# Every eighth slot's up rows added to x by VectorE in the first three stages

### What is the reference?

```python
def peer_ffn(h, w_query, sub_keys, expert_down, expert_up):
    ...
    # per token: 8 heads x 16 experts, found by product keys; g is a softmax of their scores
    def chunk(args):
        xc, ic, gc = args
        u = expert_down[ic]
        a = jax.nn.gelu(jnp.einsum('cd,chkd->chk', xc, u).astype(jnp.float32), approximate=False)
        w = (gc * a).astype(xc.dtype)
        return jnp.einsum('chk,chkd->cd', w, expert_up[ic])
...
    for l in range(DEPTH):
        h = rms_norm(x, attn_norm[l])
        ...                       # x = x + mixer(h, ...)
        h = rms_norm(x, ffn_norm[l])
        x = x + peer_ffn(h, peer_w_query[l], peer_sub_keys[l], peer_down[l], peer_up[l])
    return x
```

### What was edited?

In stages 0, 1 and 2, slots 13, 21, ... 117 (14 a stage, 42 in all) get no diagonal and no products. VectorE multiplies the up row by the slot's weight and adds x in one operation of 1024 columns, written to x. It does so in its step of that slot, ahead of the dot of 7 slots later. The gather that reuses the ring slot waits for VectorE's count there. The diagonals' buffers are numbered over the remaining slots. The step "cl" waits for both counts.

```diff
--- before.py
+++ after.py
@@ -64,6 +64,10 @@
 LAST = FOURS - 4
 BATCHES = [(n, n + BATCH) for n in range(0, FOURS, BATCH)] + [(FOURS, FOURS + 2)] + [(n, n + 1) for n in range(FOURS + 2, TOTAL)]
 BATCH_OF = {n: b for b, (first, end) in enumerate(BATCHES) for n in range(first, end)}
+
+
+SUMMED = [SLOTS * s + k for s in range(3) for k in range(13, SLOTS - 8, 8)]
+SUMMED_BY = {n: sum(1 for m in SUMMED if m < n) for n in range(TOTAL + 1)}
 
 C_ID, C_M0, C_TRI, C_ONES, C_M1, C_COS, C_SIN, C_IOTA, C_EPS, C_GC, C_END = (
     0, 128, 384, 512, 640, 896, 912, 928, 944, 945, 977)
@@ -472,7 +476,7 @@
         rows_in = [sem(f"rows_in{i}") for i in range(RING)]
         dots_done, gelu_done, w_ready = sem("dots_done"), sem("gelu_done"), sem("w_ready")
         diag_ready, up_done = sem("diag_ready"), sem("up_done")
-        half_sum = sem("half_sum")
+        half_sum, summed = sem("half_sum"), sem("summed")
         x_ready, out_written = sem("x_ready"), sem("out_written")
         end_ready = [sem("end_ready0"), sem("end_ready1")]
 
@@ -523,6 +527,13 @@
             if s == 0 and g in (0, 4):
                 return (0, 2) if g == 0 else (2, 4)
             return 4 * g, 4 * g + 4
+
+        def wait_taken(eng, n):
+
+            if n in SUMMED:
+                eng.wait_ge(summed, SUMMED_BY[n] + 1)
+            else:
+                eng.wait_ge(up_done, n - SUMMED_BY[n] + 1)
 
         def last_user(use):
             return {kept: user for user, kept in KEPT.items()}.get(use, use)
@@ -599,7 +610,7 @@
                 elif n == 8 or n % TK == 0:
                     pool.wait_ge(ids_ready, n // TK + 1)
                 if n >= RING:
-                    pool.wait_ge(up_done, n - RING + 1)
+                    wait_taken(pool, n - RING)
                 else:
                     wait_place(pool, final[n // 2], 0)
                 pool.indirect_dma_start(
@@ -746,9 +757,10 @@
             def diag(n):
                 if n == BATCHES[BATCH_OF[n]][0]:
                     act.wait_ge(w_ready, BATCH_OF[n] + 1)
-                if n >= DIAGS:
-                    act.wait_ge(up_done, n - DIAGS + 1)
-                nc.scalar.activation(diags[:, n % DIAGS, :], ident, ACT.Copy,
+                i = n - SUMMED_BY[n]
+                if i >= DIAGS:
+                    act.wait_ge(up_done, i - DIAGS + 1)
+                nc.scalar.activation(diags[:, i % DIAGS, :], ident, ACT.Copy,
                                      scale=w_now[:, n % DOTS:n % DOTS + 1]).then_inc(diag_ready, 1)
 
             act.dma_start(ident, consts[:, C_ID:C_ID + P]).then_inc(ident_in, 16)
@@ -762,7 +774,8 @@
             for step in SCHEDULE:
                 if step[0] == "slot":
                     n = step[1]
-                    diag(n + 1)
+                    if n + 1 not in SUMMED:
+                        diag(n + 1)
                     if (n + 3) % BATCH == 0 and n + 3 < FOURS:
                         gelu((n + 3) // BATCH)
                 elif step[0] == "gelu":
@@ -771,7 +784,7 @@
                     diag(step[1])
                 elif step[0] in ON_ACT:
                     phase(*step)
-            act.wait_ge(up_done, TOTAL)
+            wait_taken(act, TOTAL - 1)
             nc.scalar.copy(x[:, 1, CW:2 * CW], pairs[1][1][:, :]).then_inc(end_ready[1], 1)
 
         @block.tensor
@@ -919,9 +932,10 @@
                             mm.wait_evacuated(pe, ("out", s, c))
                             nc.tensor.matmul(pairs[s % 2][c][:, :], ident, x[:, 1, CW * c:CW * c + CW],
                                              start=True, stop=False, skip_group_check=True)
-                pe.wait_ge(diag_ready, n + 1)
+                i = n - SUMMED_BY[n]
+                pe.wait_ge(diag_ready, i + 1)
                 for c in range(2):
-                    ins = nc.tensor.matmul(pairs[s % 2][c][:, :], diags[:, n % DIAGS, :],
+                    ins = nc.tensor.matmul(pairs[s % 2][c][:, :], diags[:, i % DIAGS, :],
                                            rows[:, n % RING, D + CW * c:D + CW * c + CW],
                                            start=(j == 0 and s < 3), stop=(j == SLOTS - 1), skip_group_check=True)
                     if n == TOTAL - 1 and c == 0:
@@ -931,7 +945,8 @@
             pe.wait_ge(ident_in, 16)
             for step in SCHEDULE:
                 if step[0] in ("slot", "up"):
-                    up(step[1])
+                    if step[1] not in SUMMED:
+                        up(step[1])
                 elif step[0] in ON_PE:
                     phase(*step)
 
@@ -1182,7 +1197,8 @@
                     dve.wait_ge(half_sum, 1)
                     nc.vector.tensor_copy(x[:, 1, 0:CW], pairs[1][0][:, :]).then_inc(end_ready[0], 1)
                 elif name == "cl":
-                    dve.wait_ge(up_done, SLOTS * (s + 1))
+                    wait_taken(dve, SLOTS * (s + 1) - 1)
+                    dve.wait_ge(summed, SUMMED_BY[SLOTS * (s + 1)])
                     for c in range(2):
                         xc = x[:, t, CW * c:CW * c + CW]
                         nc.vector.tensor_tensor(xc, xc, pairs[s % 2][c][:, :], ALU.add).then_inc(x_ready, 1)
@@ -1193,6 +1209,14 @@
                 dve.wait_ge(gelu_done, b + 1)
                 nc.vector.tensor_tensor(w_now[:, a:a + end - first], gelus[:, a:a + end - first], gates[:, first:end],
                                         ALU.mult).then_inc(w_ready, 1)
+
+            def add(n):
+                t = n // SLOTS % 2
+                dve.wait_ge(w_ready, BATCH_OF[n] + 1)
+                if SUMMED_BY[n]:
+                    dve.wait_ge(summed, SUMMED_BY[n])
+                nc.vector.scalar_tensor_tensor(x[:, t, :], rows[:, n % RING, D:2 * D], w_now[:, n % DOTS:n % DOTS + 1], x[:, t, :],
+                                               ALU.mult, ALU.add).then_inc(summed, 1)
 
             def dot(m):
                 dve.wait_ge(rows_in[m % RING], 16 * (m // RING + 1))
@@ -1206,6 +1230,8 @@
                     n = step[1]
                     if (n + 2) % BATCH == 0 and n + 2 < FOURS:
                         weigh((n + 2) // BATCH)
+                    if n in SUMMED:
+                        add(n)
                     dot(n + LEAD)
                 elif step[0] == "dot":
                     dot(step[1])
```

### Where does the old version spend its time?

One profiled execution on the slowest core, in us unless ns is written; L12 is line 12 of the kernel. 1 busy time (PEld: TensorE's weight loads), 2 busy tenths in 40 slices (PEclk: granted clock), 3 DMA queues, 4 the chain that ended last, 5 costly groups with the idle time before them and its releaser, 6 DMA issues.

```text
span 1549.8 us, 12340 instructions
## 1 busy us (share of the span) xinstructions
PE 1328.8 (86%) x3486; PEld 605.5 (39%) x3486; DVE 1023.9 (66%) x2687; ACT 489.6 (32%) x1185; POOL 566.6 (37%) x516
## 2 busy tenths in 40 slices
PE   8889988999887796999797788899799878777777
PEld 3554433554342343444343344354343323222233
DVE  2227787786457776887547777887547777777554
ACT  2422424551222323552222234453212222232112
POOL 0003333343244333343334343344234445444441
PEclk9989999999899999999999999899999999999999
DMA  9707999999999999999999999999999999999996
GB/s 385 285 0 311 418 419 419 365 418 419 419 420 420 419 419 398 391 418 418 395 421 420 420 420 418 392 395 399 420 419 419 420 419 421 419 420 419 421 419 281
DMA packets 84035, 609.73 MB, mean 393 GB/s; under 512 B 9728, under 2 KB 10112, under 8 KB 11648
## 3 DMA queue, kind: packets, MB, share of 16 engines
q0 software_dynamic: 73728, 536.90, 84.5%
q1 hardware_dynamic: 9376, 71.34, 11.3%
q10 hardware_dynamic: 864, 0.71, 0.2%
HBM read 607.87 MB, written 1.05 MB: 393 GB/s over the span
## 4 chain that ended last, share of the span: by engine, by line
PE 48%; DMA 38%; DVE 9%; issue 3%; ACT 3%; POOL 0%; ACTq 0%; DVEq 0%; POOLq 0%
DMA rows<-experts,ids 37%; PE even L924 18%; PE mm L796 13%; PE odd L924 11%; DVE rows L1200 4%; PE mm L855 1%; PE tp L844 1%; ACT diags L751 1%; PE tp L906 1%; PE odd L873 1%; PE tp L863 1%; DMA cst<-consts 0%; PE tp L821 0%; DVE gate L1123 0%; PE tp L855 0%
## 5 line engine op out<-in xcount | busy, mean ns | idle before, releaser
L605 POOL DMA_INDIRECT rows<-experts,ids x512 | 566.4, 1106 | 959.9 <-PE even L924 430.9
L1200 DVE SCALAR_TENSOR_TENSOR rows<-rows,h_ffn 128x1024 f32<-128x1024 f32 x512 | 626.5, 1226 | 375.0 <-DMA rows<-experts,ids 371.2
L924 PE MATMUL odd<-rows,diags 128*128 128x512 f32 x1024 | 491.0, 619 | 103.6 <-ACT diags L751 103.3
L924 PE MATMUL even<-rows,diags 128*128 128x512 f32 x1024 | 498.3, 617 | 51.2 <-ACT diags L751 51.1
L924 PEld LDWEIGHTS odd<-rows,diags 128*128 128x128 f32 x1024 | 191.2, 195 | 367.6 <-issue 197.7
L924 PEld LDWEIGHTS even<-rows,diags 128*128 128x128 f32 x1024 | 192.4, 196 | 290.9 <-issue 206.2
L751 ACT ACTIVATE diags<-cst,w_now 128x128 f32<-128x128 f32 x512 | 183.5, 391 | 215.0 <-DVE w_now L1194 214.9
L744 ACT ACTIVATE gelus<-dots 128x4 f32<-128x4 f32 (+2 forms) x133 | 27.3, 205 | 494.7 <-DVE rows L1200 494.3
L796 PE MATMUL mm<-weights,act_t 128*128 128x512 f32 (+1 forms) x208 | 99.4, 569 | 3.4 <-DMA weights<-w_in 3.4
L796 PE MATMUL mm<-weights,h_ffn 128*128 128x512 f32 x176 | 88.9, 593 | 0.0
L744 ACT ACT_TABLE_LOAD x56 | 71.8, 1283 | 1.0
(11 more groups left out here) (141 smaller groups left out, 880.7 us busy)
## 6 DMA issues: line engine op xcount, KB each, us to landing
weights<-w_in SPq DMA_DIRECT2D x16, 1024.0 KB, 9.2
weights<-w_out SPq DMA_DIRECT2D x12, 1024.0 KB, 9.7
weights<-w_query SPq DMA_DIRECT2D x12, 1024.0 KB, 9.3
rows<-w_in SPq DMA_DIRECT2D x5, 2048.0 KB, 24.4
rows<-experts,ids POOLq DMA_INDIRECT x512, 15.2
rows<-w_out SPq DMA_DIRECT2D x2, 2048.0 KB, 29.8
rows<-w_query SPq DMA_DIRECT2D x2, 2048.0 KB, 29.1
rows<-w_in SPq DMA_DIRECT2D x2, 1024.0 KB, 8.7
```

Source lines behind the costliest of these rows:

```text
L605: pool.indirect_dma_start(out=rows[:, n % RING, :], out_offset=None, in_=experts, in_offset=bass.IndirectOffsetOnAxis(ap=ids[:, n:n + 1], ...
L924: ins = nc.tensor.matmul(pairs[s % 2][c][:, :], diags[:, n % DIAGS, :], rows[:, n % RING, D + CW * c:D + CW * c + CW], start=(j == 0 and s ...
L1200: nc.vector.scalar_tensor_tensor(part, part, 1.0, h_ffn[:, m // SLOTS % 2, :], ALU.mult, ALU.mult, accum_out=dots[:, m % DOTS:m % DOTS + 1 ...
```

### How fast was the old version?

| what | value |
|---|---|
| median of 3 runs | 1551.53 us (1550.9 to 1552.1) |
| profiled execution: its own time / its span | 1551.71 us / 1549.8 us |
| TensorE busy | 1328.8 us (86%) |
| VectorE busy | 1023.9 us (66%) |
| ScalarE busy | 489.6 us (32%) |
| GpSimd busy | 566.6 us (37%) |
| moved by DMA | 609.73 MB, mean 393 GB/s |

### Did it help?

The edit hardly moved the run time (-0.18%).

Over 20 executions of each, the changed kernel took 1548.99 us (median; 1546.45 to 1551.71) and the kernel before 1551.75 us (1548.04 to 1553.83). The ratio is 0.9982, with a 95% interval of 0.9975 to 0.9989: 2.8 us off, and 1.7 to 3.9 us by the interval. The profiled execution of the changed kernel took 1550.18 us, with a span of 1548.3 us. Of the 21 executions of the kernel before that were taken beside the last two experiments, one took 4776.87 us; it is in their median of 1551.09 us, but in no ratio.

What follows compares the result with a forecast made beforehand. It took gathers to bound the kernel mostly, TensorE some stretches; at most 12 us off TensorE there, half lost to VectorE's adds, left about 5 us off: 1547 us, 1540 to 1555 eight times in ten.

Steps and rivals of the forecast that it cites:

- moving work off TensorE buys nothing where the gathers bound the kernel: Stretches such as 426 to 465 us: DMA engines busy throughout at 420 GB/s, so relieving TensorE gains nothing.
- the gain comes from these tight stretches: Near 270 to 325, 640 to 690 and 981 to 1070 us: TensorE-bound, 9 to 10 of the 42 slots pass there.
- The size, 5 us: Whole kernel: at most 12 us off TensorE in the TensorE-bound stretches, half taken as lost, about 5 us off.
- A slot's products were priced at 2 x 0.62 us: TensorE's two products of each moved slot: 2 x 0.62 us, 52 us over 42 slots.
- Half of the gain was put down as lost to VectorE's added work: TensorE-bound stretches: VectorE takes 1.2 us more ahead of dots and attention's maxima, which feed TensorE; half the gain lost.
- the shortfall in the tight stretches, some 15 us: Bandwidth short of 420 GB/s: 5.2 us from 271 us, 2.4 and 2.0 from 1007, 2.7 each from 620 and 969.
- The strongest way to slower: Add behind the dot six slots later stalls in-order gather issue: 0.3 us per summed slot, 12 us, near 1559 us; slower 0.18.

Runs made afterwards that it cites:

- the last two experiments: Against the kernel before, 24, then all 96 of slots 32 to 63 in three stages left out of the sum: 1548.34 us (0.9983), 1547.27 us (0.9977).

### Why was the prediction right, and which terms were mis-sized?

That moving work off TensorE buys nothing where the gathers bound the kernel: right as far as the runs can tell. With only the 30 of the 42 slots moved that lie outside three tight stretches (near 270, 640 and 1020 us) the kernel took 1551.41 us against 1551.85 us, ratio 0.9997 (0.9987 to 1.0006), so a gain of up to 2.0 us is not excluded.

That the gain comes from these tight stretches, where TensorE is busy nearly throughout and the bandwidth falls short: right, and relief of TensorE there is the main cause of the measured 2.8 us (ratio 0.9982, 0.9975 to 0.9989). With only the 12 slots of those stretches moved the kernel took 1549.9 us against 1551.85 us, ratio 0.9984 (0.9975 to 0.9993), and with 24 and 96 slots of those stretches alone left out of the sum 0.9983 (0.9974 to 0.9992) and 0.9977 (0.9968 to 0.9986). TensorE's products went from 56.5% of the chain of waits between 969 and 1085 us to 3.4% with the change and 25.0% with the 12 slots alone, and only to 48.6% with the other 30. Open is how clean the split is: the intervals of the kernels with 12 and with 30 slots overlap, and the bandwidth in one profile of each does not part them.

The size, 5 us, was nearly double the measured 2.8 us, and the chances leaned too far: 0.54 had gone to faster by over 0.2%, 0.28 to within 0.2%, and 0.18% was measured. The 5 us came as near as it did by luck, since it was made of two terms that were both wrong, in opposite directions:

- A slot's products were priced at 2 x 0.62 us, and so 9 to 10 slots at 12 us at most. A slot is four records, and costs 1.93 us of busy time, 1.72 to 1.92 us in most pieces of the chain. The relief was larger than stated, not smaller: about 9.5 x 1.9 = 18 us in the tight stretches by the same count of slots, and 81 us in the whole kernel.
- Half of the gain was put down as lost to VectorE's added work. It costs nothing measurable. With the 42 slots left out of the sum, and no add, the kernel took 1550.04 us, ratio 0.9992 (0.9981 to 1.0003), no faster than with the adds. With the adds' time kept but the ring slots freed early it took 1549.02 us, ratio 0.9983 (0.9973 to 0.9994).

What the prediction had wrong beneath both is what a microsecond of shortfall is worth. It took the shortfall in the tight stretches, some 15 us, as time that could be bought; the shortfall is the time that the bandwidth missing to 420 GB/s would be worth. With the expert products of slots 32 to 63 of three stages gone altogether, 96 slots, that shortfall fell from 15.2 to 0.8 us, but the kernel gained only 3.6 us (2.2 to 5.0 by the interval). The traces show two reasons. First, by the starts of VectorE's dots (of a gathered down row with its token) the tight stretches passed 9.8 us sooner, not 14.4 us: a dot waits for the last of the 16 signals of its gather, and the mean bandwidth also counts the parts that come early. First and last signal lay 6.2 us apart behind the third tight stretch, against 1.9 us before. The shortfall of 13.3 us further on, against 5.0 us before, is in part only these early parts standing still: over the gap in the gathers that begins near 1110 us the bandwidth falls to 172 GB/s, and the lead over the kernel before stays at 4.2 us. Second, 3.9 us of the lead were lost outside the tight stretches, mostly between 342 and 623 us and after 1064 us. What took them is open. With the change itself the same count gives 3.9 us sooner in the tight stretches and 2.3 us lost outside; one profile of each kernel is behind these figures, and about 2 us of each can be chance.

The strongest way to slower was the late release: a ring slot summed by VectorE comes free behind the dot of six slots later. The mechanism exists, as GpSimd waits 122.9 us in all for the adds, at most 13.3 us at once. Its price, put at 0.3 us a slot, is nil as far as can be measured: freeing those slots after their dots instead changed the ratio from 0.9982 to 0.9983, and GpSimd then waited as long for TensorE.

ScalarE's table loads, a rival found later in the trace, explain 0.6 to 1.1 us of the missing gain, if any: with gelu computed by the exponential, so that it shares a table with the attention, the changed kernel took 1548.78 us (ratio 0.998, 0.9971 to 0.9989) and the kernel before 1552.13 us (1.0005, 0.9996 to 1.0014). The change is then worth 3.4 to 3.9 us instead of 2.8 us, which the intervals do not part.

In the Trainium skill, "Perfetto Trace Analysis", Optimization Strategy, it is said that the most-contended engine can change over a kernel's regimes, and that the regimes are then worth interleaving. The traces agree on the first: TensorE's products were 56.5% of the chain between 969 and 1085 us, and from 426 to 465 us the gathers ran at 420 GB/s. No run here interleaved the two further.

### What carries over to other kernels?

Look stretch by stretch at what holds the pace, and move only the work of the stretches where the relieved engine does: 12 of the 42 slots came near all of them (0.9984 against 0.9982). Do not take a shortfall of mean bandwidth for time: 14.4 us less of it were worth 3.6 us, even with the expert products of those stretches taken away altogether. Follow instead when the same piece of work starts in both traces, here the dot of a given slot. That shows how much sooner a stretch passes, and where the lead is lost again. Before pricing by a mean, divide a group's count by the times that its line runs, as one product can be several records.

### What did the runs show of the hardware?

About half of TensorE's relief did not show as busy time: 81 us of products were taken away but only 38.7 us of busy time went, since the records that stayed grew longer (499 against 483 ns each for the expert products), at a mean granted clock of 0.939 against 0.961. With 96 slots left out the granted clock was 0.50, the level of 1.2 GHz, throughout the stretch from 271 to 310 us, where TensorE had 29.22 of 39 us of work, and 0.885 over the kernel. The gathers ran at 420 GB/s in that stretch, so the lower level did not slow them. In the Trainium skill, "TensorE: Matmul & The Clock Gate", What's actually happening, the lower level is called the default, from which activity releases the engine; this trace agrees, with 0.93 over the same stretch when TensorE was busy for 38.94 of 39 us.

VectorE's multiply and add over 1024 columns, with x read and written, took 1281 ns, against 1225 ns for the dot over as many columns.

The 16 completion signals of one gather drift apart while the gathers run without a break, and close up where the bandwidth falls short: in the kernel before they lay 1.9 us apart around slot 328, behind a tight stretch, and 7.0 us around slot 511, behind 380 us at 418 to 421 GB/s. Bandwidth as a mean over the DMA engines does not show this.
